# Moving where the weight difference W12 - W11 is formed in the Strassen-Winograd down projection of a diffusion layer

**Profiler page.** The page is one execution under the profiler, slowest core; times in us unless marked ns, Lnnn a source line. Parts: engine busy times, 40 slices in busy tenths (PEclk is TensorE's granted clock), DMA queues, the critical chain, the costliest instruction groups (busy, mean ns, idle before and its releaser), DMA issues.

```text
span 1761.2 us, 27034 instructions
## 1 busy us (share of the span) xinstructions
PE 1742.9 (99%) x10495; PEld 1633.4 (93%) x10495; DVE 1202.8 (68%) x2553; ACT 680.8 (39%) x1219; POOL 255.4 (14%) x254
## 2 busy tenths in 40 slices
PE   8999999999999999999999999999999999999998
PEld 3999999999999999999988899999999999888876
DVE  4786566466556654454464579888888888698998
ACT  3732121234134243262243454333444443444354
POOL 1010000100000000010000062444333333100000
PEclk9999999999999999999999999999999999999999
DMA  9133433434334454165232331333322222687866
GB/s 347 48 96 112 112 92 114 131 88 145 118 99 144 134 131 157 67 239 176 93 125 94 105 117 65 96 102 116 102 67 75 73 71 68 201 277 230 268 224 244
DMA packets 216275, 236.17 MB, mean 134 GB/s; under 512 B 11568, under 2 KB 160828, under 8 KB 216148
## 3 DMA queue, kind: packets, MB, share of 16 engines
q1 hardware_dynamic: 200916, 179.54, 33.3%
q0 software_dynamic: 10752, 38.00, 6.4%
q10 hardware_dynamic: 4480, 16.91, 2.4%
HBM read 181.49 MB, written 52.92 MB: 133 GB/s over the span
## 4 chain that ended last, share of the span: by engine, by line
PE 78%; DVE 13%; DMA 3%; ACT 2%; issue 2%; SPq 1%; POOL 1%; POOLq 0%; DVEq 0%; ACTq 0%
PE ps L1415 17%; PE ps L1075 12%; PE ps L1077 12%; PE ps L1076 12%; PE ps L1357 5%; PE ps L1240 2%; PE ps L1241 2%; PE ps L1242 2%; PE ps L1432 2%; PE ps L1224 2%; PE ps L1434 2%; PE ps L1433 2%; PE ps L1228 2%; PE ps L1226 2%; DVE mid_g L2582 1%
## 5 line engine op out<-in xcount | busy, mean ns | idle before, releaser
L1075 PE MATMUL ps<-H_hi,ring_hi 128*128 128x384 f32 x1224 | 422.6, 345 | 0.9 <-DVE H_lo L2108 0.3
L1077 PE MATMUL ps<-H_hi,ring_lo 128*128 128x384 f32 x1224 | 409.5, 335 | 0.0
L1076 PE MATMUL ps<-H_lo,ring_hi 128*128 128x384 f32 x1224 | 409.5, 335 | 0.0
L1075 PEld LDWEIGHTS ps<-H_hi,ring_hi 128*128 128x128 f32 x1224 | 230.0, 188 | 4.2 <-DVE H_lo L2108 2.1
L1076 PEld LDWEIGHTS ps<-H_lo,ring_hi 128*128 128x128 f32 x1224 | 230.1, 188 | 1.0
L1077 PEld LDWEIGHTS ps<-H_hi,ring_lo 128*128 128x128 f32 x1224 | 229.8, 188 | 0.0
L2291 DVE SCALAR_TENSOR_TENSOR Cst<-Cst,GE,ps 128x257 f32<-128x257 f32 x56 | 27.0, 482 | 165.5 <-PE ps L1228 165.5
L1415 PE MATMUL ps<-T_hi,up_hi 128*128 128x288 f32 x608 | 130.5, 296 | 0.7 <-ACT held_g L1948 0.6
L1415 PE MATMUL ps<-T_hi,up_lo 128*128 128x288 f32 x608 | 130.2, 296 | 0.0
L1415 PE MATMUL ps<-T_lo,up_hi 128*128 128x288 f32 x608 | 130.1, 296 | 0.0
L2108 DVE TENSOR_TENSOR up_lo<-up_raw,up_hi 128x512 fp32r<-128x512 f32 x114 | 88.4, 778 | 57.5 <-ACT up_hi L1906 57.5
(11 more groups left out here) (322 smaller groups left out, 3642.8 us busy)
## 6 DMA issues: line engine op xcount, KB each, us to landing
raw<-in_w_in_dram SPq DMA_DIRECT2D x44, 512.0 KB, 4.1
up_raw<-in_w_up_dram SPq DMA_DIRECT2D x38, 512.0 KB, 5.2
w_raw<-in_w_down_dram SPq DMA_DIRECT2D x66, 256.0 KB, 3.3
raw<-in_w_ada_dram SPq DMA_DIRECT2D x32, 512.0 KB, 5.4
X<-z_f SPq DMA_DIRECT2D x44, 256.0 KB, 3.9
GE<-z_gates SPq DMA_DIRECT2D x72, 128.0 KB, 4.0
w_sub<-in_w_down_dram SPq DMA_DIRECT2D x33, 256.0 KB, 3.7
z_w_diff<-w_raw SPq DMA_DIRECT2D x22, 256.0 KB, 2.8
```

The costliest lines, as they stand in the source:

```text
L1075: pe.matmul(out, whi, xhi, start=first, stop=False)
L1076: pe.matmul(out, whi, xlo, start=False, stop=False)
L1077: return pe.matmul(out, wlo, xhi, start=False, stop=last)
```

**Timings so far.**

| what | value |
| --- | --- |
| time, median of 3 runs (lowest to highest) | 1763.73 us (1763.03 to 1765.2) |
| time of the profiled execution | 1763.03 us |
| span of its profile | 1761.2 us |
| TensorE matmul busy | 1742.9 us, 99% of the span |
| VectorE busy | 1202.8 us, 68% |
| ScalarE busy | 680.8 us, 39% |
| first and last matmul of the seven products' line | 1508.3 us and 1754.8 us |
| median load of an X block (256 KB), issue to landing | 3.9 us |

**Reference program.**

```python
D_MODEL, D_FF = 1024, 2816
up = _dwconv_rows(jnp.einsum('bld,df->blf', h2, w_up), conv_w, conv_b, grid)
ug, uv = jnp.split(up, 2, axis=-1)
f = jnp.einsum('blf,fd->bld', jax.nn.gelu(ug) * uv, w_down)
x = x + gt2 * _rmsnorm(f, g_post_ffn)
```

**Modification.** Product 0 now loads a second weight block, W12, into w_sub. After it has raised down_ready for a cell, VectorE writes W12 - W11 into w_sub, and SyncE stores it to DRAM, ahead of the load of the cell two further on. Product 3 loads that difference in one transfer and combines no weights; before, it loaded both blocks, combined them and stored the result for product 4, which reads it in both kernels. The loads of X21, made in cells 6 to 16 before, are made in product 1 (cells 11 to 21). The differences X12 - X11, made half in product 3 and half in product 4, are all made in product 3. As to the first four cells, their W12 blocks are loaded behind their features.

```diff
-    DIFF = (1, 3, 4, 5)
-    X21_AT = 6
+    DIFF = (1, 4, 5)
...
     def w_count(n):
-        return 16 * sum(2 if m // NC in DIFF else 1 for m in range(n % DR, n + 1, DR))
+        return 16 * sum(2 if m // NC in (0,) + DIFF else 1 for m in range(n % DR, n + 1, DR))
...
+            def store_no(n):
+                return n if n < NC else n - 3 * NC
...
             def w_load(n):
...
                 if n >= DR:
                     sp.wait_ge(down_ready, n - DR + 1)
-                    if (n - DR) // NC in (3, 4):
-                        m = n - DR - 3 * NC
+                    if (n - DR) // NC in (0, 4):
+                        m = store_no(n - DR)
                         sp.wait_ge(w_diff_stored[m % 2], 16 * (m // 2 + 1))
...
-                first = (w_block(j, 0, 0), w_block(j, 1, 1), w_block(j, 1, 0), w_block(j, 0, 1), w_block(j, 1, 1),
+                first = (w_block(j, 0, 0), w_block(j, 1, 1), w_block(j, 1, 0), w_diff_dram[0][j], w_block(j, 1, 1),
                          w_diff_dram[1][j], w_block(j, 1, 1))[p]
                 sp.dma_start(w_raw[d][:, :], first).then_inc(down_in[d], 16)
-                if n == NC:
+                if n >= DR:
+                    w_load_second(n)
+
+            def w_load_second(n):
+
+                p, j = down_cell(n)
+                d = n % DR
+                if n == 0:
                     sp.wait_ge(up_lo_done, 7 * NP)
-                if p in DIFF:
-                    second = {1: w_block(j, 0, 1), 3: w_block(j, 0, 0), 4: w_diff_dram[0][j], 5: w_block(j, 1, 0)}[p]
+                if p == 0 or p in DIFF:
+                    second = {0: w_block(j, 0, 1), 1: w_block(j, 0, 1), 4: w_diff_dram[0][j], 5: w_block(j, 1, 0)}[p]
                     sp.dma_start(w_sub[d][:, :], second).then_inc(down_in[d], 16)
...
+                elif p == 1:
+                    sp.dma_start(X21[j][:, :], f_dram[k][:, t2]).then_inc(f_in[d], 16)
...
-                if 0 <= n - X21_AT < NC:
-                    e = n - X21_AT
-                    if e == 0:
-                        sp.wait_ge(product_done, 7 * NP)
-                        for half in range(2):
-                            sp.wait_ge(half_stored[half], 16 * NP)
-                    sp.dma_start(X21[e][:, :], f_dram[e][:, t2]).then_inc(f_in[d], 16)
...
             def w_diff_store(n):
...
-                m = n - 3 * NC
-                sp.wait_ge(combined, combine_no["w", n])
+                m = store_no(n)
+                sp.wait_ge(combined, combine_no["w", n if p else n + 3 * NC])
                 if m >= 2:
                     sp.wait_ge(w_diff_stored[m % 2], 16 * (m // 2))
-                sp.dma_start(w_diff_dram[m // NC][j], w_raw[n % DR][:, :]).then_inc(w_diff_stored[m % 2], 16)
+                sp.dma_start(w_diff_dram[m // NC][j], (w_raw if p else w_sub)[n % DR][:, :]).then_inc(w_diff_stored[m % 2], 16)
...
                     for n in range(DR):
                         f_load(n)
+                    for n in range(DR):
+                        w_load_second(n)
             for n in range(DR, CELLS):
                 if n == DR + 2:
                     half_store(NP - 1, 0)
                     half_store(NP - 1, 1)
-                if (n - 2) // NC in (3, 4):
+                if n == DR:
+                    w_diff_store(0)
+                    w_diff_store(1)
+                if (n - 2) // NC in (0, 4):
                     w_diff_store(n - 2)
                 w_load(n)
                 f_load(n)
...
-                    dve.wait_ge(f_in[(k + X21_AT) % DR], f_count(k + X21_AT))
+                    dve.wait_ge(f_in[e], f_count(n + 1))
...
-                elif p in (3, 4) and j % 2 == p - 3:
+                elif p == 3:
                     combine(X12[j], X12[j], X11[j], ALU.subtract)
...
                 ins.then_inc(down_ready, 1)
+                if p == 0:
+                    dve.wait_ge(down_in[d], w_count(n))
+                    combine(w_sub[d], w_sub[d], w_raw[d], ALU.subtract)
```

More of the change, by code:

```diff
@@ L551, in cell_inputs @@
         p = n // NC
-        return {0: 2, 2: 3, 6: 1}.get(p, 0) + (0 <= n - X21_AT < NC) + (0 <= n - W12_AT < NC)
+        return {0: 2, 1: 1, 2: 3, 6: 1}.get(p, 0) + (0 <= n - W12_AT < NC)
     def f_count(n):
@@ L569, in build @@
             combine_no["f", n + 2 * NC] = len(combine_no) + 1
-        elif p in (3, 4) and n % NC % 2 == p - 3:
-            combine_no["f", n % NC + 6 * NC] = len(combine_no) + 1
+        elif p == 3:
+            combine_no["f", n + 3 * NC] = len(combine_no) + 1
+        elif p == 0:
+            combine_no["w", n + 3 * NC] = len(combine_no) + 1
     done_at, at = {}, NT
@@ L794, in w_load @@
                     sp.wait_ge(up_lo_done, 7 * (NP - 1))
-                if p in (4, 5):
-                    m = n - 4 * NC
+                if p in (3, 5):
+                    m = j + (NC if p == 5 else 0)
                     sp.wait_ge(w_diff_stored[m % 2], 16 * (m // 2 + 1))
-                first = (w_block(j, 0, 0), w_block(j, 1, 1), w_block(j, 1, 0), w_block(j, 0, 1), w_block(j, 1, 1),
+                first = (w_block(j, 0, 0), w_block(j, 1, 1), w_block(j, 1, 0), w_diff_dram[0][j], w_block(j, 1, 1),
                          w_diff_dram[1][j], w_block(j, 1, 1))[p]
                 sp.dma_start(w_raw[d][:, :], first).then_inc(down_in[d], 16)
-                if n == NC:
+                if n >= DR:
[4 more added lines that the diff above has]
+                if n == 0:
                     sp.wait_ge(up_lo_done, 7 * NP)
-                if p in DIFF:
-                    second = {1: w_block(j, 0, 1), 3: w_block(j, 0, 0), 4: w_diff_dram[0][j], 5: w_block(j, 1, 0)}[p]
+                if p == 0 or p in DIFF:
+                    second = {0: w_block(j, 0, 1), 1: w_block(j, 0, 1), 4: w_diff_dram[0][j], 5: w_block(j, 1, 0)}[p]
                     sp.dma_start(w_sub[d][:, :], second).then_inc(down_in[d], 16)
@@ L815, in f_load @@
                     sp.wait_ge(plain_stored, 16 * 3 * PLAIN)
+                elif n == NC:
+                    sp.wait_ge(product_done, 7 * NP)
                 if (p == 0 and k >= PLAIN) or p == 2:
@@ L818, in f_load @@
                         sp.wait_ge(half_stored[half], 16 * (k - PLAIN + 1))
+                elif n == NC:
+                    for half in range(2):
+                        sp.wait_ge(half_stored[half], 16 * NP)
                 if p in PLAIN_TOO:
```

**Estimate beforehand.** The prediction took matmuls on TensorE to set the pace of the products. Its terms, 3 - 1.5 + 4.5 - 0.3, gave about +5.7 us, so 1769.4 us, range 1764.6 to 1775.0.

**Effect.** The edit cost 1.2% of the run time.

The kernel became slower: 1784.47 us median (1783.01 to 1786.12) against 1763.38 us, a ratio of 1.0117 with a 95% interval of 1.01 to 1.0136. The forecast was slower too, but by 5.7 us with a range up to 1775.0 us; the time went 21.1 us up, which is outside the range.

A forecast was written before the change was run, and what follows sets the result against it.

The forecast's parts named there:

- TensorE sets the pace, and the work moves into the place that starves: Matmuls pace the products; the work goes to product 0, where TensorE already idles 2.3 us up to 1533 us.
- The prefetch loop of two cells: Cells 6 to 12: loads behind the store two cells back, three rounds short by up to 1.8 us each; 4.5 us lost.
- A short wait for W12: Start of product 0: with added combines it delays the last feature's store and cell 6's loads by about 3 us.
- A constant 0.222 us a matmul: Prefetch rounds in product 0: TensorE needs 0.222 us a matmul, so 6.7 us for two cells of 15.
- X21's loads out of the congested stretch, 1.5 us: Around cell 6: X21's loads no longer compete with its features, credited as 1.5 us gained.
- At most 0.3 us to win later: Products 3 and 4: TensorE idles only 0.27 and 0.00 us, bounding the gain from removed work at about 0.3 us.

**Why the prediction had the direction and missed the size.**

**The main cause.** The 11 stores of W12 - W11 stand in the one in-order load queue of SyncE, each behind VectorE's combine of a cell that has only just been worked on, and ahead of the loads two cells further on. With each store moved one cell later the kernel took 1776.50 us instead of 1784.47 us, with the same bytes and the same work of VectorE. With the W12 blocks of the first four cells loaded early as well (both mends, from here on) it took 1771.97 us, and with both mends and the stores left out 1763.08 us, while combines and W12 loads remained; the kernel before took 1763 us. With both mends, the stores kept and the 11 W12 loads left out instead it took 1772.49 us, so it is not the bytes of the loads. Together, the stores' place (8.0 us of the time by moving them one cell) and what leaving them out gives beyond that (8.9 us; 8.3 us if each is taken against the kernel before as measured beside it) make 17 us of the 21; the late W12 blocks of the first four cells make 4.0 us.

VectorE's combines and the W12 loads are not free either. At a wait that all these kernels have at the same place in product 3 (1618.77 us in the kernel before) the changed kernel is 23.9 us late, the one with both mends 11.9 us (1630.70 us) and the one without the stores 3.8 us (1622.54 us). These 3.8 us are what all the rest of the change costs up to there; a gain behind that place, told below, hides them in the time.

**TensorE sets the pace, and the work moves into the place that starves: right.** TensorE's added waits all lie in products 0 and 1, 13.6 us from 1508 to 1578 us. Product 0 was not the one place with waits before, though: products 5 and 6 had 2.4 us.

**The prefetch loop of two cells: right mechanism, and the term that was sized wrong.** This is the step that failed. The prediction took three rounds from cell 6 to cell 12, each short by up to 1.8 us, and put down 4.5 us; by the runs the stores' place in the queue cost about 17 us. The round itself was sized well: it was reckoned at 8.5 us for two cells, and VectorE's first low parts of cells 4, 6 and 8 started 9.33 and 8.36 us apart, with TensorE waiting 0.65 us at cell 6 and 1.23 us at cell 8. But all three rounds were reckoned as rounds of product 0, and the step into product 1 is dearer. From cell 10 on VectorE also forms the weight difference of the next cell before it splits its own, so it needs a load one cell earlier, and that load stands behind the store of the cell it has just finished. There VectorE waited 5.01 us and 4.77 us for w_sub, and TensorE 4.63 us at cell 10 and 2.13 us at cell 11. Loads that run one cell further ahead took 8.0 us off the time.

**"A short wait for W12" at the start: wrong.** The prediction looked at VectorE's combine, which needs W12, and put the shift, with the added combines, at 3 us. But ScalarE's first split, which needs only W11, waits for the same semaphore, whose count now includes W12; W12 was issued behind all features of the first four cells. Where the prediction had a short wait on VectorE, ScalarE idled 10.29 us, VectorE got cell 0 at 1510.91 us instead of 1504.40 us, and product 0 began at 1513.82 us instead of 1508.31 us. With W12 loaded early the time fell by 4.0 us, so the size (3 us) was not far off, by luck: another engine waited, for longer. The Trainium skill, in "DMA: Bandwidth & Descriptors", section "Why a DMA increments its semaphore by 16 and not by 1", says that a semaphore short of its full count does not tell which bytes have landed. No run here tried a smaller count; the trace shows that the wait for the full count was ended by the load that ScalarE does not read.

**A constant 0.222 us a matmul: wrong, and no term of the sum.** After waits of 4.65, 2.00, 4.63 and 2.13 us TensorE ran at about half speed for some microseconds: matmuls started 0.43 us apart instead of 0.23 us, which fits the lower and the upper of the two levels of the clock, 1.2 and 2.4 GHz. Two pairs of neighbours, behind the first wait and then a little later:

```profile
1516.89 0.63 PE L1448 MATMUL ps<-B_hi,A_hi 128*128 128x512 f32 x1
1517.32 0.63 PE L1449 MATMUL ps<-B_lo,A_hi 128*128 128x512 f32 x1
...
1520.67 0.39 PE L1448 MATMUL ps<-B_hi,A_hi 128*128 128x512 f32 x1
1520.89 0.39 PE L1449 MATMUL ps<-B_lo,A_hi 128*128 128x512 f32 x1
```

The windows of the changed kernel from 1508 us, here with TensorE's busy time, its granted clock, DMA share and GB/s only:

```profile
1508.00:1514.00 6.00, 1.35 (x10) 0.85 0.36 132
1514.00:1520.00 6.00, 6.00 (x16) 0.58 0.20 80
1520.00:1526.00 6.00, 6.00 (x28) 1.00 0.38 126
```

Sixteen matmuls ran from 1514 to 1520 us and 28 in the next 6 us, both with TensorE busy throughout. Over products 0 and 1 this came to about 9.0 us, two thirds as much as the 13.6 us of added waits; the figure is an estimate from the matmuls that were missing at 0.222 us each. The Trainium skill, in "TensorE: Matmul & The Clock Gate", section "What's actually happening", says that the clock is set by how busy TensorE has been recently; the rows agree, with 1.35 us busy of 6.00 us before the slow stretch. In the kernel before, waits of 1.46 and 0.83 us left the granted clock at 1.00. The length of a wait does not decide alone: with both mends a wait of 2.75 us was followed by matmuls at full speed, and one of 3.91 us by slow ones.

**X21's loads out of the congested stretch, 1.5 us: not confirmed.** With that move alone the kernel took 1762.52 us, a ratio of 0.9996 (0.9986 to 1.0005). That shows no gain, but a gain of 1.5 us lies inside the interval.

**At most 0.3 us to win later: too small.** The prediction looked for idle time in products 3 and 4, where work is taken away, and said that nothing is recovered behind product 1. The gain appeared in products 5 and 6, where TensorE's waits went from 2.4 to 0.2 us. Why VectorE is less late there was not isolated. At a wait that both kernels have at the same place in product 3 the changed one was 23.9 us late (1642.65 against 1618.77 us), and at the end 20.5 us (1781.7 against 1761.2 us), so 3.4 us were given back; 2.2 us of it are these waits, and the rest was not traced. The kernel without the stores gives back 3.5 us in the same stretch.

**What stays open.** Whether the stores would do no harm on a queue of another engine was not tried. Nor was the order of the queue told apart from the wait for a store to land before its slot is loaded again, in the 8.9 us that leaving the stores out gave. In the changed kernel itself no wait for a landing shows from 1500 to 1580 us; in the kernel with the W12 loads left out the queue waited 17.3 us for VectorE ahead of stores and 3.7 us for landings, which points to the order but is no price. The bytes of the stores themselves were never left out without their waits; only an equal number of loaded bytes was.

**What to carry to other kernels.**

A store that must wait for a compute engine should not stand ahead of loads in an in-order queue, for it turns the prefetch depth into the distance between that store and the load behind it; count that distance also where an engine looks one item ahead. When a buffer joins a semaphore that others already wait for, look up every engine that waits for the count, not only the reader of the new buffer. Where TensorE would wait for several microseconds, price the slower matmuls that can follow as well: here they cost 9.0 us beside 13.6 us of added waits.

**What the runs showed that I had not expected.**

A wait of TensorE of a few microseconds can cost more than itself, because the matmuls behind it run at half speed: 16 instead of 28 in 6 us. What comes back when the cause is taken away is another matter: with the late start mended, product 0 began 5.75 us earlier (1508.07 instead of 1513.82 us), yet the time fell by only 4.0 us, since later waits grew. And the DMA queues at 0.94 busy were not the limit they seemed: without the 11 loads of 256 KB of product 0 the kernel took 1772.49 us, against 1771.97 us with them.
